# The first normalised tile is transposed one k product later at four borders

### What is the reference?

```python
x = x + _rmsnorm(merged @ w_o[i], g_post_mix[i])
h = _rmsnorm(x, g_pre_ffn[i])
u = _causal_dwconv(h @ w_up[i], w_conv[i], b_conv[i])
...
h = h + rms_norm(mix, a_norm_post[a])
ff = squared_relu_mlp(rms_norm(h, mlp_norm_pre[layer]), mlp_w_up[layer], mlp_w_down[layer])
h = h + rms_norm(ff, mlp_norm_post[layer])
if layer == N_A - 1:
    k_sh, v_sh = shared_kv(h, kv_norm, w_kv)
```

### Which lines change?

At the borders behind `w_o`, `h_out`, `down0` and `d_out`, the eight transposes of tile 0 stand in TensorE's program behind the first of the last three k products of tile 3. Before, they stood ahead of all three. (In `out_product` one k is one half of the columns, so that two of them make the same six matmuls.)

```diff
                 tail = []
                 for tt in range(TT):
-                    if tt == TT - 1 and turn is not None:
-                        turn_tile(turn, 0)
                     for k in range(nk - 3, nk):
+                        if tt == TT - 1 and turn is not None and k == nk - 2:
+                            turn_tile(turn, 0)
                         if tt == 0:
...
             for tt in range(TT):
-                if tt == TT - 1:
-                    turn_tile(4, 0)
                 for k in range(KD + 2, 2 * KD):
+                    if tt == TT - 1 and k == KD + 4:
+                        turn_tile(4, 0)
                     out_product(k, (tt,))
...
             for tt in range(TT):
-                if tt == TT - 1:
-                    turn_tile(6, 0)
                 for k in range(KD + 2, 2 * KD):
+                    if tt == TT - 1 and k == KD + 4:
+                        turn_tile(6, 0)
                     out_product(k, (tt,), "d_out")
```

### What did one profiled run look like?

The page is one execution under the profiler, slowest core; times in us unless marked ns, Lnnn a source line. Parts: engine busy times, 40 slices in busy tenths (PEclk is TensorE's granted clock), DMA queues, the critical chain, the costliest instruction groups (busy, mean ns, idle before and its releaser), DMA issues.

```text
span 2169.9 us, 27018 instructions
## 1 busy us (share of the span) xinstructions
PE 2096.1 (97%) x10814; PEld 1722.8 (79%) x10814; DVE 1057.5 (49%) x1762; ACT 829.0 (38%) x1521; POOL 280.0 (13%) x337
## 2 busy tenths in 40 slices
PE   7999989999999999899999999999999989999998
PEld 6987557888887877788887888888877768888887
DVE  4442846565555343666665533433555546333334
ACT  3144745353333233423233422322445545223222
POOL 8300000010000000223232100000433101000000
PEclk9999999999999999999999999999999999999999
DMA  6435512323332222221212223222332212332222
GB/s 145 93 113 90 66 40 59 117 72 95 97 97 96 97 96 79 88 78 59 77 60 78 75 96 97 98 97 96 112 107 88 75 52 88 97 97 97 98 97 78
DMA packets 172346, 192.00 MB, mean 88 GB/s; under 512 B 22866, under 2 KB 141949, under 8 KB 172221
## 3 DMA queue, kind: packets, MB, share of 16 engines
q1 hardware_dynamic: 168301, 176.30, 26.1%
q0 software_dynamic: 3904, 13.97, 3.5%
q10 hardware_dynamic: 16, 0.00, 0.0%
HBM read 182.91 MB, written 7.34 MB: 88 GB/s over the span
## 4 chain that ended last, share of the span: by engine, by line
PE 91%; DVE 3%; ACT 2%; DMA 1%; issue 1%; POOL 1%; SPq 0%; POOLq 0%; ACTq 0%; DVEq 0%
PE bank L2416 25%; PE bank L2286 12%; PE bank L2288 12%; PE bank L2287 12%; PE bank L2826 2%; PE bank L2353 2%; PE bank L2354 2%; PE bank L2355 2%; PE bank L2861 1%; PE bank L2863 1%; PE bank L2862 1%; PE bank L2882 1%; PE bank L2884 1%; PE bank L2883 1%; PE bank L2555 1%
## 5 line engine op out<-in xcount | busy, mean ns | idle before, releaser
L1546 DVE TENSOR_TENSOR WHL<-raw,WHL 128x1024 fp32r<-128x1024 f32 x310 | 393.6, 1271 | 501.7 <-ACT WHL L935 501.4
L935 ACT ACTIVATE WHL<-raw 128x1024 fp32r<-128x1024 f32 x310 | 326.4, 1054 | 542.8 <-PE bank L2416 344.4
L2286 PE MATMUL bank<-HXh,WHL 128*128 128x512 f32 x1152 | 454.6, 395 | 2.7 <-DVE BIG L1762 1.6
L2288 PE MATMUL bank<-HXh,WHL 128*128 128x512 f32 x1152 | 449.7, 390 | 0.0
L2287 PE MATMUL bank<-HXl,WHL 128*128 128x512 f32 x960 | 373.6, 389 | 0.0
L2416 PE MATMUL bank<-WHL,HXh 128*128 128x512 f32 x1376 | 369.3, 390 | 0.7 <-ACT BIG L935 0.7
L2416 PEld LDWEIGHTS bank<-WHL,HXh 128*128 128x128 f32 x1376 | 257.7, 188 | 55.9 <-issue 1.9
L2286 PEld LDWEIGHTS bank<-HXh,WHL 128*128 128x128 f32 x1152 | 217.0, 188 | 51.0 <-issue 6.9
L2288 PEld LDWEIGHTS bank<-HXh,WHL 128*128 128x128 f32 x1152 | 216.8, 188 | 46.2
L2416 PE MATMUL bank<-WHL,HXl 128*128 128x512 f32 x688 | 211.9, 389 | 0.0
L2287 PEld LDWEIGHTS bank<-HXl,WHL 128*128 128x128 f32 x960 | 180.3, 188 | 36.6
(11 more groups left out here) (318 smaller groups left out, 3245.1 us busy)
## 6 DMA issues: line engine op xcount, KB each, us to landing
raw<-in_mlp_w_up_dram SPq DMA_DIRECT2D x64, 512.0 KB, 4.6
raw<-in_mlp_w_down_dram SPq DMA_DIRECT2D x64, 512.0 KB, 4.4
raw<-in_w_up_dram SPq DMA_DIRECT2D x44, 512.0 KB, 5.1
raw<-in_a_w_in_dram SPq DMA_DIRECT2D x32, 512.0 KB, 4.6
raw<-in_w_in_dram SPq DMA_DIRECT2D x24, 512.0 KB, 4.8
raw<-in_w_down_dram SPq DMA_DIRECT2D x22, 512.0 KB, 4.1
raw<-in_w_kv_dram SPq DMA_DIRECT2D x16, 512.0 KB, 4.2
rel_dram<-GB POOLq DMA_DIRECT2D x1, 5120.0 KB, 53.8
```

The lines of the kernel that those rows point to most:

```text
L935: return a.activation(dst, src, ACT.Copy, **k)
L1546: v.tensor_tensor(dst(1), src, dst(0).bitcast(F32), ALU.subtract).then_inc(w_lo, 1)
L2286: m.matmul(b[:, :], w[0][:, k, :], x[0][:, k, :], start=(k == 0), stop=False)
L2288: return m.matmul(b[:, :], w[1][:, k, :], x[0][:, k, :], start=False, stop=(k == KD - 1))
```

### What were the times without the change?

| | |
|---|---|
| median of 3 runs | 2173.66 us (2173.38 to 2174.19) |
| the profiled execution's own time | 2171.69 us |
| its span | 2169.9 us |
| granted clock | 0.995 |
| PE busy | 2096.1 us (97%) |
| DVE busy | 1057.5 us (49%) |
| ACT busy | 829.0 us (38%) |
| PE's share of the chain that ended last | 91% |
| all waits of PE at L2337 (the transposes) for DVE L1507 | 10.0 us, 6 times, longest 4.1 us |

### Faster or slower?

The edit hardly moved the run time (-0.28%).

| | before | after |
|---|---|---|
| median of 7 runs each | 2173.68 us (2173.38 to 2175.35) | 2166.86 us (2163.58 to 2171.02) |
| the profiled execution's own time, and its span | 2171.69 us, 2169.9 us | 2166.86 us, 2165.1 us |
| granted clock, mean of the profiled execution | 0.995 | 0.993 |
| PE busy | 2096.1 us | 2098.3 us |

The ratio is 0.9972, with a 95% interval of 0.9962 to 0.9982: the kernel is 6.8 us faster by the medians, against 4.75 us forecast, and the time lies 1.0 us under the range. The two profiled executions differ by less, 4.8 us in span.

A forecast was written before the change was run, and what follows sets the result against it. TensorE was taken as the bound at all four borders, idle 1.31 us each for the first normalised tile. Three borders at 1.36 us plus 0.67 us gave 4.75 us: predicted 2168.9 us, range 2167.9 to 2171.4 us.

The forecast's parts named there:

- One group of products fills the wait: At all four borders, six products (1.36 us) fit into TensorE's wait of about 1.45 us; upper bound 5.4 us.
- The second tile and the low halves follow: Behind the first tile, VectorE starts the low halves 1.36 us earlier at three borders, 0.67 us near 1550 us.
- Nothing else moves the time: Same instructions, nothing added; the TensorE product runs behind the borders keep the 4.75 us unless weight splits come late.
- The forecast's way to a slower kernel: Tile 1's earlier transposes collide at borders, delaying a weight split: about 1.3 us lost each, 2175 or 2178.5 us; slower 0.03.

The follow-up runs named there:

- run 109: Not a run's label but a count: the unchanged kernel before was run 109 times over all chips, 2167.49 to 2176.47 us, mean 2172.76 us.

### Why was the prediction right about the waits and wrong about the time?

**What was measured, and the main cause.** The kernel became 6.8 us faster by the first medians, 2173.68 to 2166.86 us, where 4.75 us were forecast. The main cause is that TensorE no longer stands idle ahead of the first transposes at the four borders. This is worth 4.8 us and is shown; the other 2.0 us aren't tied to one cause. Compared instruction by instruction with the kernel before, in three traces with the whole change the borders gave 1.35 to 1.37, 1.36 to 1.37, 0.73 to 0.76 and 1.33 to 1.34 us, and with one or two borders changed alone each gave the same and the others nothing.

**One group of products fills the wait: right.** The forecast took the wait as the 1.31 us of the trace plus about 0.15 us by which a product's modelled end lies behind the moment at which the next one could start, so that six products of 1.36 us fit entirely. The gain was 1.35 us, not 1.31.

**The second tile and the low halves follow: right at all four.** The low halves are the low parts of the normalised tokens, which VectorE writes and the next product needs. The forecast let them start as much earlier as VectorE had idle time there. At the first border VectorE's idle ahead of the low halves fell from 1.95 to 0.57 us. At the third border it was 0.67 us and was used up; TensorE's wait for those halves rose from 0.37 to 0.96 us, and the border gave 0.75 us, against 0.67 forecast. The sum of the forecast, 3 x 1.36 + 0.67 = 4.75 us, was 4.8 us in the traces. The idle time is short at that border because VectorE's residual addition takes 2.46 us there and 1.28 us at the first, while GpSimd multiplies weights. In the kernel before (the addition; GpSimd's two multiplications; the same two instructions over the whole kernel, shortest, median and longest in ns):

```profile
1552.44 2.46 DVE L1595 SCALAR_TENSOR_TENSOR X<-PB,small,X 128x1024 f32<-128x1024 f32 x1
1551.91 4.74 POOL L704 TENSOR_TENSOR raw<-raw,cols 128x1024 f32<-128x1024 f32 x2
L1595 DVE SCALAR_TENSOR_TENSOR X<-PB,small,X x20: 1280/1285/2455, 427.6 to 1816.4; 128x1024 f32<-128x1024 f32 x20
L704 POOL TENSOR_TENSOR raw<-raw,cols x24: 1888/1897/2879, 1533.5 to 1703.7; 128x1024 f32<-128x1024 f32 x24
```

The other 19 such additions have no multiplication of weights beside them and took 1.28 to 1.29 us; the second multiplication, which begins during the addition, is the one that took 2.88 us, where the median is 1.90 us. By the Trainium skill, "SBUF — State Buffer", section "SBUF: two separate sides", GpSimd and a VectorE operation with two SBUF inputs take a shared pair of ports exclusively, and the later one waits. By that rule, the trace agrees, each of the two being about 1 us longer. No run moved the multiplications, so the cause rests on this comparison within the trace and isn't tested.

**Nothing else moves the time: this step failed.** The forecast let the stages behind the borders only keep the gain ("in which a gain isn't given back"), put any change of the granted clock there at nothing without a reason, and took three runs within 0.8 us as the time of the kernel before. So its lower bound, 2167.9 us, lay only about 0.3 us beyond the most that it thought the waits could give (5.4 us). Two things were missing.

First, a place some 60 us ahead of the last border changed too. In the kernel before, TensorE runs at half clock (1.2 GHz) for 3.4 us near 1742 us, right behind waits of 1.68 and 0.63 us in attention; twenty small matmuls there take 3.72 us in place of 2.47, and the stretch costs 1.58 us in all. It was in all five traces in which nothing ahead of it was changed (the unchanged kernel three times, the border near 1805 us alone twice), and in none of six in which a border ahead of it was (all four borders three times, the ones near 434 and 1550 us, the ones near 1194 and 1805 us, and the one near 1194 us alone, which moved the work by only 1.35 us). The waits in front of it are the same in both. The sixth is the weakest: in the trace with the border near 1194 us alone, an earlier stretch at half clock already stood near 1170 us instead of 1138 us, ahead of what was changed. So in these traces the loss of this stretch goes with moving the work up by 1.35 us or more ahead of it, and 4.8 + 1.6 = 6.4 us is what the change and this stretch make together there. The whole spans of single executions say less, as other stretches at half clock lie elsewhere in each: the first profiled pair differs by 4.8 us. The Trainium skill, "TensorE: Matmul & The Clock Gate", section "What's actually happening", says that the throttled clock is the default which activity lifts, and that the window in which activity is watched is free-running and doesn't reset when a kernel starts. By that rule, the trace agrees that equal waits end with a fall in one execution and without one in another.

Second, the times themselves are wide. The seven runs of before that gave the first median lay between 2173.38 and 2175.35 us. With those of all chips it was run 109 times: 2167.49 to 2176.47 us, mean 2172.76 us, and 52 of them under 2173.38 us, so all first seven came from the upper half. The changed kernel in 27 runs: 2163.30 to 2172.07 us, mean 2167.62 us. The means differ by 5.1 us, with an interval of 1.1 us to either side (1.96 times the root of the summed variances of the means). That holds the waits alone (4.8 us) and leaves the 6.4 us just outside. But the medians of the same runs, 2173.42 and 2166.86 us, differ by 6.6 us. So the timed runs don't settle how much of the 2.0 us beyond the waits is the stretch near 1742 us and how much is which runs were drawn.

**The forecast's way to a slower kernel: it didn't come, and its price was added up wrongly.** The forecast feared that the earlier transposes collide with other work at the borders and cost 1.3 us at each beyond the gain; at four borders that is 2178.9 us, not the 2175 us that it names. No border lost anything. One weight did come late ahead of the third border in the first trace of the changed kernel, for 0.38 us, and in neither of the other two.

**What stays open.** It isn't known how often the timed runs have that stretch. The fastest of the unchanged kernel (2167.49 us) is 4.2 us above the fastest of the changed one (2163.30 us), which fits the waits alone; but with the borders near 1194 and 1805 us alone, whose waits are 2.7 us, the fastest run (2163.87 us) is 3.6 us under it, which doesn't. Nor is it known why the clock falls at this place for one alignment and not for another: the traces show that it does, not by what rule.

### What carries over to other kernels?

When an in-order TensorE waits for a small operation, put a ready group of products no longer than the wait ahead of it, and size the wait from when the last product would let the next one start and not from its modelled end; then follow the chain one step on and count no more than the idle time of the engine that comes next. For a change of some microseconds in a kernel of two thousand, compare the starts of the same instructions in both traces, step by step: the steps repeated within 0.04 us, while the time of one and the same kernel spread over 9 us. A range for a time needs that spread in it, and seven runs that agree don't show how wide it is. When a place is found by looking at traces, count only the later traces as its test.

### What did the runs show of the hardware?

- At one place whose own waits were 1.68 and 0.63 us in all eleven traces, the granted clock fell to 1.2 GHz for 3.4 us in the five in which nothing ahead of it was changed and stayed at 2.4 GHz in the six in which the work came 1.35 us or more earlier.
- VectorE's addition of 128x1024 with two inputs in SBUF took 2.46 us beside a GpSimd multiplication and 1.28 to 1.29 us in its 19 other places; the GpSimd multiplication that began during it took 2.88 us, where the median is 1.90 us.
- The mean granted clock of an execution says little between two kernels. The changed kernel's 27 runs had a mean clock of 0.9931, 102 runs of the kernel before 0.9938, and yet the changed one was 5.1 us faster by the means; part of it is in the end, where TensorE has nothing left to do. The windows of the last microseconds, before and then after:

```profile
2165.00:2169.90 4.90, 0.00 (x0) 0.00 (x0) 1.55 (x2) 0.00 (x0) 0.56 (x1) 0.84 0.27 107
```

```profile
2160.00:2165.00 5.00, 0.00 (x0) 0.00 (x0) 1.68 (x2) 0.00 (x0) 0.63 (x2) 0.52 0.28 111
```

The clock is 0.84 in one and 0.52 in the other, with no matmul in either: it lowers the mean and costs nothing.
